# All low parts of the weight chunks on VectorE, none on GpSimd, in a two-layer encoder on eight cores

## The chip, the cores and the metric

One Trainium2 chip, eight of its cores, one program on all of them. Each core works on its own 128 rows of output; there is no exchange between cores. The metric is the device time in microseconds (us) of the slowest core. TensorE (PE) multiplies, VectorE (DVE) and ScalarE (ACT) do elementwise work, GpSimd (POOL) does a little more of it, and SyncE (SP) issues the weight transfers.

## The reference

Two sequences, of 256 and 512 tokens, go through the same two encoder layers:

```
h = rms_norm(x, attn_norm);  proj = h @ w_in              # q, k, v of two head groups
o_g = softmax attention of 8 heads, axial rope on q and k
o_d = differential attention of 4 heads (softmax 1 - lam * softmax 2), rms_norm of each head
x = x + concat(o_g, o_d) @ w_out
h = rms_norm(x, ffn_norm)
x = x + (silu(h @ w_gate) * (h @ w_up)) @ w_down          # inner width 2816
```

and a last `rms_norm`. The model width is 1024. Everything is float32.

## The kernel before

**Products of three terms.** A float32 product is made of three passes of TensorE. Each operand is split into a high part (rounded to the type `F32R`) and a low part (what is left), and `mm3` adds hi·hi, hi·lo and lo·hi in PSUM. Its three lines, L1385 to L1387, make most of TensorE's work. In layer 1 a core needs only 128 rows of its own, so every weight is used for 128 rows, once.

**Weight chunks.** All weights stream through in 184 chunks of 128 x 1024 floats (512 KB), in the order of the list `STREAM`. SP loads chunk n into a raw buffer (`w_raw`, later also parts of `x` and `stage`), ACT makes `w_hi` of it (`high`, L669), then DVE or POOL makes `w_lo = w_raw - w_hi` (`low`, L951 on DVE, L607 on POOL), then PE uses both. The split buffers number 4 before the feed-forward and 6 in it (`SPLIT_FF`): the high part of chunk n+6 waits until PE is done with chunk n. A raw buffer is free for the next transfer when its low part is made.

**Chunk numbers that the text uses.** 110 to 113 are the first column half of `w_out` of layer 1, 114 to 117 the second half. 118 to 183 are the feed-forward of layer 1: six blocks q of inner columns (five of 512, one of 256), for each the gate chunks, the up chunks and the down chunks of the block before it. A full block has 12 chunks, each of 6 matmuls over 512 columns.

**Who makes which low part.** `low_on_pool(n)` gives POOL 19 chunks: 113, 115, and each fourth of the feed-forward of layer 1 (119, 123, ... 183). DVE makes the other 165.

**The order on DVE and POOL.** There is no scheduler; each engine runs its list in the order in which it is written. On DVE, `split_beside(chunk)` puts the low parts of the chunks some places ahead beside the work of this one. Between them stand, in the output projection of layer 1, the additions to `x` (L1221), the gain-weighted halves of the row (`gained_half`, L989), which PE then transposes (L1412), and the low halves of the transposed row (L997); and in each block of the feed-forward one `gated` product (L1238), which PE transposes (L1694), and one low part of that transpose (L1250). On POOL the low parts stand behind the head norms of layer 1's attention (`head_rms`: L560, L562, L602).

Of the kernel before, what the change touches and what calls it, by code (L numbers as in the profile page):

```python
# [15 lines left out]
F32 = mybir.dt.float32  # L16
# [3 lines left out]
ALU = mybir.AluOpType  # L20
# [92 lines left out]
def wide_chunks(q):  # L113


    n = WIDE[q][2]
    turns = 1 if q else 2
    return [(kind, q, h * n // turns + i) for h in range(turns) for kind in ("wide_gate", "wide_up")
            for i in range(n // turns)]
# [4 lines left out]
STREAM = []  # L124
# [14 lines left out]
AT = {_c: _n for _n, _c in enumerate(STREAM)}  # L139
CHUNKS = len(STREAM)  # L140
# [13 lines left out]
RAW_SLOT = [_n % RAW if _n < MORE_RAW else _ring[(_n - MORE_RAW) % len(_ring)] for _n in range(CHUNKS)]  # L154
# [5 lines left out]
SPLIT_SLOT, SPLIT_BEFORE = [], []  # L160
# [7 lines left out]
SPLIT_AT, _next = [], FIRST_SPLIT  # L168
# [5 lines left out]
    SPLIT_AT.append(_now)  # L174


def low_on_pool(n):

    return STREAM[n] in (("out", 1, 0, 3), ("out", 1, 1, 1)) or STREAM[n][0] in ("wide_gate", "wide_up", "row_down") and n % 4 == 3


def group_after(j):

    return FIRST.index(j) - 1 if j in FIRST[1:] else LAST_G if j == FT - 1 else None
# [24 lines left out]
def norm_event(l, m, t):  # L209

    return (0, T + NQ[0], 2 * T + NQ[0] + NQ[1])[l] + (T if m else 0) + t
# [5 lines left out]
def build(nc, x_seq, w_in, w_out, gqa_q_norm, gqa_k_norm, lam_vectors, sub_gains, gains, w_gate_up, w_down,  # L217
          ident_c, rope_c, laminit_c, y):
    ctx = ExitStack()
    with ctx:  # L220
        def sb(name, shape, dt=F32, where=ctx):
            return where.enter_context(nc.sbuf_tensor(name, shape, dt))
# [18 lines left out]
        w_raw = [sb(f"w_raw{s}", [P, 1024])[:, :] for s in EXTRA_HT]  # L241
        w_raw = [sb(f"w_raw{s}", [P, 1024])[:, :] for s in range(RAW)] + [x[:, t, :] for t in range(1, T)] + w_raw
        w_hi = [sb(f"w_hi{s}", [P, 1024], F32R) for s in range(SPLIT)]
        w_lo = [sb(f"w_lo{s}", [P, 1024], F32R) for s in range(SPLIT)]
# [86 lines left out]
        gain_loaded = [Signal(f"gain_loaded{i}") for i in range(2)]  # L331
        w_loaded = [Signal(f"w_loaded{s}") for s in range(len(w_raw))]
        w_hi_done = Signal("w_hi_done")
        w_lo_done = [Signal("w_lo_done"), Signal("w_lo_done_pool")]
        w_used = Signal("w_used")
        pool_consts = Signal("pool_consts")
        lam_step = Signal("lam_step")
# [92 lines left out]

        def split_done(n):

            own = low_on_pool(n)
            return w_lo_done[own].sem, w_lo_done[own].at(0, sum(low_on_pool(m) == own for m in range(n)))

        def source(chunk):

            kind, *a = chunk
            if kind == "in":
                l, g, i = a  # L440
                c0, cols, k, _ = PROJ[g]
                return win[l, :, i * k:(i + 1) * k, c0:c0 + cols]
            if kind == "out":
                l, c, i = a
                return wout[l, :, 2 * i:2 * i + 2, c * COLS:(c + 1) * COLS]
            if kind in ("gate", "up"):
                c0 = a[0] * P + (FF if kind == "up" else 0)
                return wgu[0, :, :, c0:c0 + P]
            if kind == "down":
                g, c, i = a  # L450
                j = FIRST[g] + 2 * i
                return wdn[0, :, j:j + 2, c * COLS:(c + 1) * COLS]
            if kind in ("wide_gate", "wide_up"):
                q, i = a
                c0, w, _, k = WIDE[q]
                c0 += FF if kind == "wide_up" else 0
                return wgu[1, :, i * k:(i + 1) * k, c0:c0 + w]
            return wdn[1, :, a[0]:a[0] + 1, :]
# [33 lines left out]
        def _(sp):  # L492
# [3 lines left out]
            def load_weights(n):  # L496
                s = RAW_SLOT[n]
                if RAW_BEFORE[n] is not None:

                    sp.wait_ge(*split_done(RAW_BEFORE[n]))  # L500
                elif s in EXTRA_X:

                    sp.wait_ge(h_ready.sem, h_ready.at(0, norm_event(1, 0, T - 1)))
                elif s in EXTRA_HT:

                    sp.wait_ge(proj_done.sem, proj_done.at(1, len(UNITS[1]) - 1))
                elif s in EXTRA_STAGE:

                    sp.wait_ge(v2_done.sem, v2_done.at(1, len(VALUED[1]) - 1))
                src = source(STREAM[n])  # L510
                sp.dma_start(w_raw[s].rearrange("p (k c) -> p k c", k=src.shape[1]),
                             src).then_inc(w_loaded[s].sem, 16)
# [35 lines left out]
        def _(pool):  # L548
# [8 lines left out]
            def inverse_rms(l, e, sums, sums_ready, mean, mean_ready, out, out_ready, eps):  # L557

                pool.wait_ge(sums_ready.sem, sums_ready.at(l, e))
                pool.tensor_tensor(mean, sums, eps, ALU.add).then_inc(mean_ready.sem, 1)  # L560
                pool.wait_ge(mean_ready.sem, mean_ready.at(l, e))
                pool.tensor_tensor(out, mean, neg_half[:, 0:out.shape[1]], ALU.pow).then_inc(out_ready.sem, 1)  # L562

            def row_rms(l, m, t, eps=eps_col[:, 0:1]):
                e = norm_event(l, m, t)
                c = slice(e % T, e % T + 1)
                inverse_rms(0, e, ss[:, c], ss_done, ms[:, c], ms_done, rstd[:, c], rstd_done, eps)
# [33 lines left out]
                pool.wait_ge(o_taken.sem, o_taken.at(l, d))  # L601
                pool.tensor_scalar(mix[:, s, :], mix[:, s, :], orstd[:, c], None, ALU.mult).then_inc(mix_diff.sem, 1)  # L602

            def low(n):
                pool.wait_ge(w_hi_done.sem, w_hi_done.at(0, n))
                s = SPLIT_SLOT[n]
                pool.tensor_tensor(w_lo[s][:, :], w_raw[RAW_SLOT[n]], w_hi[s][:, :].bitcast(F32),  # L607
                                   ALU.subtract).then_inc(w_lo_done[1].sem, 1)

            pool.wait_ge(pool_consts.sem, 3)  # L610
            for l in range(L):
                nq = NQ[l]
# [26 lines left out]
                    pool.wait_ge(h_ready.sem, h_ready.at(0, norm_event(l, 1, nq - 1)))  # L639
                    load_gain(2 * l + 3)  # L640

            squares_beside = AT[wide_chunks(0)[1]]
            for n in range(CHUNKS):
                if low_on_pool(n):
                    low(n)
                if n == SPLIT_AT[squares_beside][-1]:
                    row_rms(1, 1, 0)

            pool.wait_ge(ss_half_done.sem, ss_half_done.at(0, 0))
            pool.tensor_tensor(ms_half[:, :], ss_half[:, :], eps_col[:, 0:1], ALU.add).then_inc(ms_half_done.sem, 1)  # L650
# [5 lines left out]
        def _(act):  # L656
# [184 lines left out]
            def act1_high(q):  # L841

                c0, w, _, _ = WIDE[q]
                act.wait_ge(act_tr.sem, act_tr.at(0, q))
                act.activation(actT1_hi[:, c0 // P:(c0 + w) // P, :],
                               bank[:, BANK_PT + q % 2, 0:w].rearrange("p (k q) -> p k q", q=P),
                               ACT.Copy).then_inc(actT_hi_done.sem, 1)
# [98 lines left out]
        def _(dve):  # L946
            def low(n):

                dve.wait_ge(w_hi_done.sem, w_hi_done.at(0, n))
                s = SPLIT_SLOT[n]  # L950
                dve.tensor_tensor(w_lo[s][:, :], w_raw[RAW_SLOT[n]], w_hi[s][:, :].bitcast(F32),  # L951
                                  ALU.subtract).then_inc(w_lo_done[0].sem, 1)

            def split_beside(*chunk):
                for n in SPLIT_AT[AT[chunk]]:
                    if not low_on_pool(n):
                        low(n)

            def normed_row(l, m, t):

# [297 lines left out]
            for l in range(L):  # L1258
# [66 lines left out]
                if nq > 1:  # L1325
                    for j in range(FT):
# [7 lines left out]
                        if g is not None and g < LAST_G:  # L1334
                            for c in range(2):
                                n = GROUPS[g] // 2
# [45 lines left out]
        def _(pe):  # L1382
# [11 lines left out]
            def split_ready(n):  # L1394
                pe.wait_ge(*split_done(n))
# [514 lines left out]
```

## Time and profile before

| | |
|---|---|
| median of 3 runs | 878.53 us (878.07 to 882.2) |
| span of the profiled execution, slowest core (core 1) | 876.9 us |
| spans of the other cores | 871.3 to 876.9 us |
| PE busy | 834.5 us (95%) |
| DVE busy | 534.7 us (61%) |
| ACT busy | 404.2 us (46%) |
| POOL busy | 141.3 us (16%) |
| the chain that ended last | PE 71%, DVE 19% of the span |

The span runs from the first to the last instruction of a core. The median is 1.6 us above the span of the profiled execution; the prediction takes this as what lies around the span. Busy shares are means over stages with different limits: the last 120 us, where POOL makes low parts, look different from the rest.

### The profile page before, as it was taken

How to read it: one execution, taken by the hardware profiler on the slowest of the kernel's cores; microseconds unless marked ns; L12 is line 12 of the kernel's file. 1: busy time of each engine (PE TensorE's matmuls, PEld its weight loads, DVE VectorE, ACT ScalarE, POOL GpSimd, SP SyncE). 2: the span in 40 equal slices, each digit the busy share in tenths (PEclk: the TensorE clock that was granted, in tenths of full speed). 3: DMA queues.
4: the chain of work that ended last, by engine and by line, in shares of the span. 5: the costliest groups of instructions: out<-in, count | busy, mean ns of one | idle time of the engine just before them, and what ended most of it. 6: DMA issues, size and time to landing. Idle time of an engine off the chain costs nothing.

```text
span 876.9 us, 12586 instructions; the slowest of 8 cores (871.3 to 876.9 us)
## 1 busy us (share of the span) xinstructions
PE 834.5 (95%) x5046; PEld 686.5 (78%) x5046; DVE 534.7 (61%) x735; ACT 404.2 (46%) x714; POOL 141.3 (16%) x173
## 2 busy tenths in 40 slices
PE   5899999998999999999999999999999998799996
PEld 4788877866788888888888888888888776578775
DVE  5657469899754543343343343343278599689994
ACT  5443329888633522222213213223155548688772
POOL 2132002137411000000000000000011000635551
PEclk9999999999999999999999999999999999999998
DMA  8833220000032733323323323323026506799970
GB/s 203 250 97 100 92 93 6 3 1 2 1 99 69 192 97 96 96 73 120 97 73 120 96 73 120 96 74 118 25 73 195 190 2 205 250 292 334 312 239 24
DMA packets 85580, 102.99 MB, mean 117 GB/s; under 512 B 3473, under 2 KB 53009, under 8 KB 85522
## 3 DMA queue, kind: packets, MB, share of 16 engines
q1 hardware_dynamic: 84944, 100.09, 36.9%
q0 software_dynamic: 576, 2.10, 0.8%
q8 instruction: 40, 0.66, 0.3%
q14 instruction: 18, 0.15, 0.1%
q10 hardware_dynamic: 2, 0.00, 0.0%
HBM read 101.65 MB, written 0.52 MB: 117 GB/s over the span
## 4 chain that ended last, share of the span: by engine, by line
PE 71%; DVE 19%; DMA 2%; ACT 2%; issue 2%; SPq 1%; POOL 1%; DVEq 0%; POOLq 0%; ACTq 0%
PE bank L1385 12%; PE bank L1387 12%; PE bank L1386 12%; PE bank L1634 9%; PE bank L1636 9%; PE bank L1635 9%; DVE w_lo L951 9%; PE bank L1490 3%; DVE neg_max L1141 3%; DMA w_raw<-in_w_in 2%; DVE probT L1162 2%; PE bank L1482 2%; DVE stage L1157 1%; PE bank L1477 1%; PE bank L1429 1%
## 5 line engine op out<-in xcount | busy, mean ns | idle before, releaser
L669 ACT ACTIVATE w_hi<-w_raw 128x1024 fp32r<-128x1024 f32 x161 | 168.4, 1058 | 308.3 <-PE bank L1636 149.9
L951 DVE TENSOR_TENSOR w_lo<-w_raw,w_hi 128x1024 fp32r<-128x1024 f32 x149 | 202.8, 1378 | 160.9 <-ACT w_hi L669 160.2
L1385 PE MATMUL bank<-w_hi,hT 128*128 128x512 f32 (+1 forms) x448 | 172.3, 385 | 2.8 <-ACT stage L744 2.4
L1387 PE MATMUL bank<-w_hi,hT 128*128 128x512 f32 (+1 forms) x448 | 168.3, 376 | 0.0
L1386 PE MATMUL bank<-w_lo,hT 128*128 128x512 f32 (+1 forms) x448 | 168.1, 375 | 0.0
L1634 PE MATMUL bank<-hT,w_hi 128*128 128x512 f32 (+1 forms) x368 | 140.0, 381 | 0.1
L1635 PE MATMUL bank<-hT,w_hi 128*128 128x512 f32 (+1 forms) x368 | 139.8, 380 | 0.0
L1636 PE MATMUL bank<-hT,w_lo 128*128 128x512 f32 (+1 forms) x368 | 139.8, 380 | 0.0
L1385 PEld LDWEIGHTS bank<-w_hi,hT 128*128 128x128 f32 x448 | 86.4, 193 | 19.0 <-ACT stage L744 2.8
L1387 PEld LDWEIGHTS bank<-w_hi,hT 128*128 128x128 f32 x448 | 85.9, 192 | 15.2
L1386 PEld LDWEIGHTS bank<-w_lo,hT 128*128 128x128 f32 x448 | 86.6, 193 | 13.8
L1385 PE MATMUL bank<-w_hi,actT_hi 128*128 128x512 f32 x220 | 85.9, 391 | 0.2 <-DVE actT_lo L1243 0.2
L1387 PE MATMUL bank<-w_hi,actT_lo 128*128 128x512 f32 x220 | 85.6, 389 | 0.0
L1386 PE MATMUL bank<-w_lo,actT_hi 128*128 128x512 f32 x220 | 85.6, 389 | 0.0
L1634 PEld LDWEIGHTS bank<-hT,w_hi 128*128 128x128 f32 x368 | 69.2, 188 | 13.3 <-DVE hT L997 0.4
L1635 PEld LDWEIGHTS bank<-hT,w_hi 128*128 128x128 f32 x368 | 69.2, 188 | 13.2
L1636 PEld LDWEIGHTS bank<-hT,w_lo 128*128 128x128 f32 x368 | 69.2, 188 | 13.1
L560 POOL TENSOR_TENSOR ms<-ss,eps_col 128x1 f32<-128x1 f32 x13 | 2.7, 204 | 411.8 <-ACT junk L686 411.8
L1490 PEld LDWEIGHTS bank<-v,probT 128*128 128x128 f16 x1200 | 51.1, 99 | 15.3 <-issue 6.9
L1490 PE MATMUL bank<-v,probT 128*128 128x64 bf16 (+1 forms) x1200 | 56.7, 203 | 4.7 <-DVE probT L1162 3.8
L1256 DVE TENSOR_TENSOR x<-x,bank 128x512 f32<-128x512 f32 x48 | 32.7, 685 | 44.7 <-PE bank L1387 44.7
L765 ACT ACTIVATE stage<-bank,neg_max 128x512 f32<-128x512 f32 x80 | 54.3, 688 | 8.5 <-DVE neg_max L1141 8.4
(122 smaller groups left out, 1029.0 us busy)
## 6 DMA issues: line engine op xcount, KB each, us to landing
w_raw<-in_w_gate_up SPq DMA_DIRECT2D x75, 512.0 KB, 4.8
w_raw<-in_w_down SPq DMA_DIRECT2D x37, 512.0 KB, 4.8
w_raw<-in_w_in SPq DMA_DIRECT2D x36, 512.0 KB, 4.5
w_raw<-in_w_out SPq DMA_DIRECT2D x13, 512.0 KB, 3.8
stage<-in_w_gate_up SPq DMA_DIRECT2D x7, 512.0 KB, 7.0
x<-in_w_gate_up SPq DMA_DIRECT2D x6, 512.0 KB, 7.0
x<-in_w_down SPq DMA_DIRECT2D x6, 512.0 KB, 9.4
x<-in_x_seq SPq DMA_DIRECT2D x4, 512.0 KB, 8.2
```

What stands on the lines that cost most here:

```text
L669: act.activation(w_hi[SPLIT_SLOT[n]][:, :], w_raw[RAW_SLOT[n]], ACT.Copy).then_inc(w_hi_done.sem, 1)
L765: act.activation(prob[:, b, h, :], bank[:, 2 * b + h, :], ACT.Exp, bias=neg_max[:, b, h:h + 1], accum_out=row_sum[:, e % ROWS, h:h + 1]).t ...
L951: dve.tensor_tensor(w_lo[s][:, :], w_raw[RAW_SLOT[n]], w_hi[s][:, :].bitcast(F32), ALU.subtract).then_inc(w_lo_done[0].sem, 1)
L1141: dve.tensor_reduce(neg_max[:, b, :], bank[:, 2 * b:2 * b + 2, :], AX.X, ALU.max, negate=True).then_inc(max_done.sem, 1)
L1256: dve.tensor_tensor(xs, xs, bank[:, down_bank(g, c, t), :], ALU.add).then_inc(down_added.sem, 1)
L1385: pe.matmul(out, a_hi, b_hi, start=first, stop=False)
L1386: pe.matmul(out, a_hi, b_lo, start=False, stop=False)
L1387: return pe.matmul(out, a_lo, b_hi, start=False, stop=last)
L1490: last = pe.matmul(out, probT[:, b, a, k, :], v[i][:, k, vcol:vcol + width], start=(k, a, i) == terms[0], stop=(k, a, i) == terms[-1])
L1634: pe.matmul(o, hi[:, k, :], a_hi, start=k == 0, stop=False)
L1635: pe.matmul(o, hi[:, k, :], a_lo, start=False, stop=False)
L1636: last = pe.matmul(o, lo[:, k, :], a_hi, start=False, stop=k == KT - 1)
```

## The change

POOL makes no low parts any more. DVE makes all 184, each at the place in its list at which its neighbours stand. One semaphore counts them all, in chunk order.

```diff
-def low_on_pool(n):
-    return STREAM[n] in (("out", 1, 0, 3), ("out", 1, 1, 1)) or STREAM[n][0] in ("wide_gate", "wide_up", "row_down") and n % 4 == 3
...
-        w_lo_done = [Signal("w_lo_done"), Signal("w_lo_done_pool")]
+        w_lo_done = Signal("w_lo_done")
...
         def split_done(n):
-            own = low_on_pool(n)
-            return w_lo_done[own].sem, w_lo_done[own].at(0, sum(low_on_pool(m) == own for m in range(n)))
+            return w_lo_done.sem, w_lo_done.at(0, n)
...
-            def low(n):
-                pool.wait_ge(w_hi_done.sem, w_hi_done.at(0, n))
-                s = SPLIT_SLOT[n]
-                pool.tensor_tensor(w_lo[s][:, :], w_raw[RAW_SLOT[n]], w_hi[s][:, :].bitcast(F32),
-                                   ALU.subtract).then_inc(w_lo_done[1].sem, 1)
...
-            squares_beside = AT[wide_chunks(0)[1]]
-            for n in range(CHUNKS):
-                if low_on_pool(n):
-                    low(n)
-                if n == SPLIT_AT[squares_beside][-1]:
-                    row_rms(1, 1, 0)
+            row_rms(1, 1, 0)
...
             def split_beside(*chunk):
                 for n in SPLIT_AT[AT[chunk]]:
-                    if not low_on_pool(n):
-                        low(n)
+                    low(n)
```

DVE's list in the output projection of layer 1, before, from the last probabilities of the attention on. The number in `w_lo0` is that of the split buffer; the low parts are of chunks 114, 116, 117, 118, 120 and 121.

```order
L1162 SCALAR_TENSOR_TENSOR probT<-bank,map_scale,probT 128x512
L1175 SCALAR_TENSOR_TENSOR hT<-bank,sub_gain,hT 128x128 x3
L951 TENSOR_TENSOR w_lo0<-x,w_hi0 128x1024
L951 TENSOR_TENSOR w_lo2<-w_raw9,w_hi2 128x1024
L1221 TENSOR_TENSOR x<-x,bank 128x512
L951 TENSOR_TENSOR w_lo3<-w_raw10,w_hi3 128x1024
L951 TENSOR_TENSOR w_lo4<-w_raw11,w_hi4 128x1024
L989 TENSOR_TENSOR stage<-x,gain 128x512
L951 TENSOR_TENSOR w_lo0<-w_raw13,w_hi0 128x1024
L951 TENSOR_TENSOR w_lo1<-w_raw14,w_hi1 128x1024
L997 TENSOR_TENSOR hT<-bank,hT 128x512
```

The same place of the changed kernel, whose line numbers are some 18 lower.

```order
L1144 SCALAR_TENSOR_TENSOR probT<-bank,map_scale,probT 128x512
L934 TENSOR_TENSOR w_lo3<-x,w_hi3 128x1024
L1157 SCALAR_TENSOR_TENSOR hT<-bank,sub_gain,hT 128x128 x3
L934 TENSOR_TENSOR w_lo0<-x,w_hi0 128x1024
L934 TENSOR_TENSOR w_lo1<-x,w_hi1 128x1024
L934 TENSOR_TENSOR w_lo2<-w_raw9,w_hi2 128x1024
L1203 TENSOR_TENSOR x<-x,bank 128x512
L934 TENSOR_TENSOR w_lo3<-w_raw10,w_hi3 128x1024
L934 TENSOR_TENSOR w_lo4<-w_raw11,w_hi4 128x1024
L934 TENSOR_TENSOR w_lo5<-w_raw12,w_hi5 128x1024
L971 TENSOR_TENSOR stage<-x,gain 128x512
```

Three low parts have come in: that of chunk 113 ahead of the three mixed rows (`hT`, `sub_gain`), those of 115 and 119 ahead of the first half of the gained row (`stage<-x,gain`).

DVE's list around the last full `gated` product, before: the low parts of chunks 174, 176, 177 and 178 stand ahead of it.

```order
L951 TENSOR_TENSOR w_lo0<-stage,w_hi0 128x1024
L951 TENSOR_TENSOR w_lo2<-w_raw0,w_hi2 128x1024
L951 TENSOR_TENSOR w_lo3<-w_raw1,w_hi3 128x1024
L951 TENSOR_TENSOR w_lo4<-w_raw2,w_hi4 128x1024
L1238 SCALAR_TENSOR_TENSOR gated<-bank,rstd,silu 128x512
L951 TENSOR_TENSOR w_lo0<-w_raw4,w_hi0 128x1024
L1250 TENSOR_TENSOR actT_lo<-bank,actT_hi 128x512
```

The same place of the changed kernel.

```order
L934 TENSOR_TENSOR w_lo0<-stage,w_hi0 128x1024
L934 TENSOR_TENSOR w_lo1<-w_raw5,w_hi1 128x1024
L934 TENSOR_TENSOR w_lo2<-w_raw0,w_hi2 128x1024
L934 TENSOR_TENSOR w_lo3<-w_raw1,w_hi3 128x1024
L934 TENSOR_TENSOR w_lo4<-w_raw2,w_hi4 128x1024
L934 TENSOR_TENSOR w_lo5<-w_raw3,w_hi5 128x1024
L1220 SCALAR_TENSOR_TENSOR gated<-bank,rstd,silu 128x512
L934 TENSOR_TENSOR w_lo0<-w_raw4,w_hi0 128x1024
L1232 TENSOR_TENSOR actT_lo<-bank,actT_hi 128x512
```

The low parts of 175 and 179 have come in, the latter directly ahead of `gated`.

## Rows read from the trace of the kernel before

**Rows 1.** Cores: span, mean granted TensorE clock.

```profile
core 0: 871.4 us, clock 0.997
core 1: 876.9 us, clock 0.988
```

**Rows 2.** Chain of waits, core 1, 757 to 858 us: shares by line.

```profile
by line: DVE w_lo L951 73.5%; issue 6.9%; DVE gated L1238 3.4%; DVE stage L989 2.8%; DVE actT_lo L1250 2.4%; PE bank L1387 2.3%; ACT w_hi L669 2.1%; PE bank L1385 1.8%; PE bank L1386 1.8%; DVE x L1221 0.7%; PE bank L1694 0.7%; PE bank L1412
```

**Rows 3.** Busy time by stretch: engines, then granted clock, DMA share, GB/s.

```profile
790.00:800.00 10.00, 10.00 (x46) 8.28 (x45) 10.00 (x7) 8.35 (x9) 5.29 (x2) 1.00 1.01 336
850.00:860.00 10.00, 6.96 (x44) 6.44 (x43) 9.09 (x7) 4.71 (x5) 2.60 (x1) 0.83 0.01 2
```

**Rows 4.** L951 in 300 to 690 us: shortest/median/longest in ns.

```profile
L951 DVE TENSOR_TENSOR w_lo<-w_raw,w_hi x73: 1217/1225/1227, 302.2 to 687.7; 128x1024 fp32r<-128x1024 f32 x73
```

**Rows 5.** Timeline of DVE, a feed-forward block: start, duration, instruction.

```profile
798.37 1.21 DVE L951 TENSOR_TENSOR w_lo<-stage,w_hi 128x1024 fp32r<-128x1024 f32 x1
...
800.64 3.42 DVE L951 TENSOR_TENSOR w_lo<-w_raw,w_hi 128x1024 fp32r<-128x1024 f32 x1
803.98 0.74 DVE L1238 SCALAR_TENSOR_TENSOR gated<-bank,rstd,silu 128x512 f32<-128x512 f32 x1
```

**Rows 6.** Timeline of POOL: chunks 143 and 179.

```profile
800.39 2.59 POOL L607 TENSOR_TENSOR w_lo<-w_raw,w_hi 128x1024 fp32r<-128x1024 f32 x1 [3.03 <-ACT w_hi L669]
...
852.92 2.60 POOL L607 TENSOR_TENSOR w_lo<-w_raw,w_hi 128x1024 fp32r<-128x1024 f32 x1 [2.98 <-ACT w_hi L669]
```

**Rows 7.** L951 in 640 to 877 us: count, busy us, mean ns, idle before.

```profile
L951 DVE TENSOR_TENSOR w_lo<-w_raw,w_hi 128x1024 fp32r<-128x1024 f32 x56 | 89.4, 1630 | 8.0 <-ACT w_hi L669 7.5
```

**Rows 8.** Timeline of DVE, output projection: chunk 114, first gained half.

```profile
756.10 1.52 DVE L951 TENSOR_TENSOR w_lo<-x,w_hi 128x1024 fp32r<-128x1024 f32 x1 [0.59 <-ACT w_hi L669]
...
765.91 0.68 DVE L989 TENSOR_TENSOR stage<-x,gain 128x512 f32<-128x512 f32 x1
```

**Rows 9.** Timeline of PE, output projection: row halves transposed (L1412).

```profile
762.57 0.39 PE L1387 MATMUL bank<-w_hi,hT 128*128 128x512 f32 x1
766.64 0.66 PE L1412 MATMUL bank<-ident,stage 128*128 128x128 f32 x4 [3.69 <-DVE stage L989]
...
773.48 0.65 PE L1412 MATMUL bank<-ident,stage 128*128 128x128 f32 x4
```

**Rows 10.** Timeline of PE, feed-forward of layer 1, core 1.

```profile
803.53 0.39 PE L1387 MATMUL bank<-w_hi,hT 128*128 128x512 f32 x1
...
804.21 0.39 PE L1387 MATMUL bank<-w_hi,hT 128*128 128x512 f32 x1
804.78 0.66 PE L1694 MATMUL bank<-ident,gated 128*128 128x128 f32 x4 [0.18 <-DVE gated L1238]
...
822.31 0.66 PE L1694 MATMUL bank<-ident,gated 128*128 128x128 f32 x4 [0.49 <-DVE gated L1238]
...
854.00 0.28 PE L1387 MATMUL bank<-w_hi,hT 128*128 128x256 f32 x1
857.32 1.12 PE L1694 MATMUL bank<-ident,gated 128*128 128x128 f32 x4 [3.04 <-DVE gated L1238]
...
866.01 0.38 PE L1694 MATMUL bank<-ident,gated 128*128 128x128 f32 x2
```

**Rows 11.** The same on core 0, whose times are 4 us earlier.

```profile
853.09 0.66 PE L1694 MATMUL bank<-ident,gated 128*128 128x128 f32 x4 [3.02 <-DVE gated L1238]
...
860.57 0.38 PE L1694 MATMUL bank<-ident,gated 128*128 128x128 f32 x2
```

**Rows 12.** Timeline of POOL: head norms of layer 1.

```profile
744.87 1.04 POOL L562 TENSOR_TENSOR orstd<-oms,neg_half 128x1 f32<-128x1 f32 x1
...
747.73 0.57 POOL L562 TENSOR_TENSOR orstd<-oms,neg_half 128x1 f32<-128x1 f32 x1
```

**Rows 13.** Timeline of DVE beside the first of these.

```profile
744.75 0.75 DVE L1157 SCALAR_TENSOR_TENSOR stage<-stage,ratio 128x512 f32<-128x512 f32 x1
```

**Rows 14.** DMA, issues of 834.6 to 835.3 us: KB, us to landing.

```profile
w_raw<-in_w_down SPq DMA_DIRECT2D x2, 512.0 KB, 10.9
```

More of the change, by code:

```diff
@@ L951, in low @@
                 dve.tensor_tensor(w_lo[s][:, :], w_raw[RAW_SLOT[n]], w_hi[s][:, :].bitcast(F32),
-                                  ALU.subtract).then_inc(w_lo_done[0].sem, 1)
+                                  ALU.subtract).then_inc(w_lo_done.sem, 1)
             def split_beside(*chunk):
                 for n in SPLIT_AT[AT[chunk]]:
-                    if not low_on_pool(n):
-                        low(n)
+                    low(n)
             def normed_row(l, m, t):
```

## The prediction

> **What bounds the kernel now.** Begin with the cores: core 1 is one of the two slowest, and core 0, 5.5 us shorter, has the higher clock [rows 1]; all that follows is core 1. The page's mean of 61% for DVE hides the stage in question, so read the stretches next: from 790 to 800 us both DVE and PE are busy 10.00 of 10 us, and from 850 to 860 PE falls to 6.96 [rows 3]. Which of two full engines holds the other? The chain of waits from 757 to 858 us says DVE's low parts, 73.5%, while PE's three matmul lines have under 7% together [rows 2].
>
> Then why is DVE full? A low part takes 1217 to 1227 ns in all 73 cases of 300 to 690 us, where POOL makes none [rows 4]. In the feed-forward of layer 1 the mean is 1630 ns [rows 7], and the timeline shows two kinds: some of 1.21 us, others of 3.42 [rows 5]. The long one at 800.64 ends at 804.06. POOL's own low part runs from 800.39 to 802.98 [rows 6], and 802.98 plus 1.14 is 804.1. So DVE did nothing until POOL was done and then took its usual time. (1.14 and not 1.225, because a successor starts 0.08 us before the shown end: 803.98 against 804.06 [rows 5].) A low part on POOL thus spares DVE 1.14 us and can cost it 2.3.
>
> PE is only just held. Its 512-column matmuls start 0.227 us apart (803.53 to 804.21, three of them) although each is shown with 0.39 [rows 10]. A wait before a transpose is therefore the shown idle plus 0.16. The waits are for `gated` and for the gained half of the row: 3.69 us idle at 766.64 [rows 9], 0.18 at 804.78, 0.49 at 822.31 (and once more, the same, 17.5 us later), 3.04 at 857.32 [rows 10]. Between them PE goes at its own pace, so these waits are nearly all that can be won.
>
> **What moves.** 19 low parts go from POOL to DVE. DVE's price for each is taken from the undisturbed row, 1.14 us back to back, since nothing else on POOL is long after the change. Bounds: 1.14 and, if the long times had another cause, the mean of 1.63 [rows 7]. The lower value is nearest, because 3.42 is explained by POOL's end to within 0.1 us, and short ones stand in the same block. A full block of 12 chunks then takes DVE 12 x 1.14 + 2 x 0.74 = 15.2 us (`gated` with 0.74 [rows 5], the low part of its transpose taken as no longer). PE's period from 804.78 to 822.31 is 17.53 [rows 10], and 16.9 without its wait. DVE has 1.7 us to spare, and PE becomes the bound.
>
> Now the places, in order.
>
> *The last head norm.* The low part of chunk 113 now stands on DVE while POOL works on the head norms, on which the output projection waits. One of POOL's tiny operations took 1.04 us at 744.87 and its like 0.57 at 747.73 [rows 12]; beside the long one DVE was in an instruction with two SBUF inputs until 745.50 [rows 13]. So the two engines hold each other up, in either direction. The loss is between 0 and one low part, 1.14; I take 0.6.
>
> *First half of the row.* From the low part of 114 at 756.10 to the gained half at 765.91 DVE's queue takes 9.81 us [rows 8]. Afterwards it holds six low parts and one addition of a shape like that half (0.68): 6 x 1.14 + 0.68 = 7.5. That is 2.3 less, with the 0.6 above 1.7: PE transposes at 764.9, not 766.64, still waiting some 2 us.
>
> *Second half.* From 766.64 to 773.48 are 6.84 us [rows 9]. Afterwards DVE needs two low parts and one half of `hT` (0.7), 3.0 us; then PE has two chunks, 12 x 0.227 = 2.7, while DVE does one low part, one addition and the second gained half, 1.14 + 0.68 + 0.68 = 2.5, beside it. That is 5.7, a gain of 1.1. Both halves: 2.8. What is late next is the clock: PE still waits here, and such waits are followed by stretches at 1.2 GHz (0.83 mean granted after the 3.04 wait [rows 3, 10]). I take 0.6 off for that: 2.2 us. Bounds: 0.6 (a full low part lost above, 1.1 more at the low clock) and 3.4 (neither loss).
>
> *The three short waits* before a transpose: 0.18 + 0.16, and twice 0.49 + 0.16 [rows 10]: 1.6 us, all of it, since DVE is ahead by then.
>
> *The wait before the last full transpose.* `gated` now stands behind the low part of chunk 179. Its high part is there when POOL starts at 852.92 [rows 6]; 852.92 + 1.14 + 0.74 = 854.8, against 857.32. PE's last matmul ahead started at 854.00 [rows 10], so it waits some 0.6 us instead of 3.2. Gain 2.5.
>
> *The clock behind that wait.* From that transpose to the next core 1 needs 866.01 - 857.32 = 8.69 us [rows 10], core 0 for the same work 860.57 - 853.09 = 7.48 [rows 11]. Core 1's granted clock falls there [rows 3]. With a wait of 0.6 I expect no fall: after the waits of up to 0.65 the next transpose is no later than the matmuls make it. Gain 1.2, bounds 0 and 1.2.
>
> Sum: 2.2 + 1.6 + 2.5 + 1.2 = 7.5 us. The profiled span was 876.9, so 869.4; the median of the runs is 1.6 above that span, so **871.0 us**, 0.9% faster. The last low part (183) now stands ahead of the last small `gated` product, which costs nothing as long as PE's three chunks behind 857 us (4 us of matmuls) cover one low part of 1.14; without that cover it would cost 1.14.
>
> **Rivals.** *DVE stays the bound and the kernel is slower.* Should the long low parts be due to something that stays, say the full transfer queues of the same stretch (DMA share 1.01 [rows 3]), each costs the mean, 1.63: 12 x 1.63 + 1.48 = 21.0 us a block against 17.5, over 5.5 blocks of 12 chunks 19 us, so 898 us. It decides from 1.34 us per low part on ((17.53 - 1.48) / 12). Against it: low parts of 1.2 us in the very same blocks. The Trainium skill, Perfetto Trace Analysis, "Optimizing Scalar/DVE Operations", says that with VectorE saturated it can pay to give some of its work to ScalarE or even GpSimd, and in the same breath that GpSimd shares a read port with it; by its first half, taking 17 low parts of the feed-forward back at 1.225 us would cost 21 us, 899. The trace sides with the second half. Chance 0.05.
>
> *The gain is hidden.* PE is busy 10.00 of 10 us in the blocks [rows 3]; if its waits reappear under another name (ScalarE's high part, which needs PE's buffer), only the 1.6 us of short waits are won: 877. For it: six split buffers are a short lead. Against: PE's starts show no wait other than those listed. Chance 0.06.
>
> *The weights do not come faster.* The transfers of chunks 179 and 180, issued from 834.6 on, took 10.9 us to land, so about 845.7 [rows 14]; POOL could start on 179 at 852.92 [rows 6], which leaves some 6 us after its high part. PE will be 3.8 us earlier there (2.2 + 1.6), so the transfers still cover it, with 2 us left. If they slip by more, the 3.7 us behind that place are lost: 874.8. The Trainium skill, SBUF — State Buffer, "A bandwidth-pool intuition that's wrong (but worth ruling out)", says that HBM is almost always the bottleneck end to end; by it nothing would be gained, 878.5. The chain, which has no transfer among its lines [rows 2], speaks against that here. Chance 0.05.
>
> **How the numbers follow.** My forecast has 0.84. Its own bounds: all upper values give 3.4 + 1.6 + 2.5 + 1.2 = 8.7, 869.8 us, and 868 if the slowest core loses one more stretch at the low clock; all lower ones 0.6 + 1.6 + 2.5 + 0 = 4.7, 873.8. The range 868 to 875 takes in these and the transfers' rival, and leaves out the other two, 0.11, and some of the edges. Half a per cent is about what a measurement of this kernel can tell from none: faster by more is below 874.1, which is the forecast, 0.84; within it are the hidden gain and the late weights, 0.11; slower is DVE as the bound, 0.05.
>
> **What would show it.** Low parts on DVE all of 1.2 us up to the end, none of 3.4. DVE busy about 9 of 10 us in the blocks, with idle ended by ScalarE's high parts. PE's transposes of `gated` 16.9 us apart with no idle named `gated`; the wait before the last full one under 1 us, and 7.5 us from there to the next. A head norm on POOL of about 1.1 us near 753. I am wrong if low parts stay longer than 1.34 us, if a high part waits for a transfer, or if PE shows a new wait in the blocks.

## The result, and the profile of the changed kernel

| | before | changed |
|---|---|---|
| median | 878.36 us (4 runs, 878.07 to 882.2) | 869.54 us (4 runs, 868.70 to 871.41) |
| ratio | | 0.9874, interval 0.9843 to 0.9905 |
| profiled execution | 876.9 us span | 868.7 us, span 866.9 |
| DVE busy | 534.7 us (61%) | 526.2 us (61%) |
| POOL busy | 141.3 us (16%) | 89.8 us (10%) |

By the medians the changed kernel is 8.8 us (1.0%) faster; 7.5 us (0.9%) were forecast. The ratio on record, 0.9874, is a larger gain than the 0.990 of the medians, but its interval holds both. The ratios and medians below leave out executions in which the cores of a die ran at a visibly lower clock than the rest; one experiment's profiled execution was such a one, and only its times are used.

The cores stand closer together than those of [rows 1].

```profile
core 4: 866.9 us, clock 0.997
core 7: 862.0 us, clock 0.997
```

The chain of waits of core 4, 757 to 850 us, shares by line. It answers to [rows 2]; L1367 to L1369 are the three matmul lines, L934 is DVE's low part.

```profile
by line: PE bank L1367 28.1%; PE bank L1369 27.8%; PE bank L1368 27.7%; DVE w_lo L934 8.2%; PE bank L1676 2.6%; issue 2.0%; ACT w_hi L652 1.2%; DVE gated L1220 0.8%; DVE hT L979 0.7%; DVE stage L971 0.6%; DVE x L1203 0.6%; PE bank L1394 0.5
```

DVE's low parts fell from 73.5% to 8.2%, and the matmuls took their place. The stretches that answer to [rows 3] (busy PE, PEld, DVE, ACT, POOL; granted clock; DMA share; GB/s):

```profile
790.00:800.00 10.00, 10.00 (x47) 8.24 (x46) 9.71 (x10) 7.71 (x8) 0.00 (x0) 1.00 0.98 293
840.00:850.00 10.00, 9.46 (x60) 8.41 (x59) 8.94 (x9) 6.93 (x8) 0.00 (x0) 1.00 0.52 186
```

PE is full in the first stretch and busy 9.46 of 10 us in the second, where it had fallen to 6.96; DVE is no longer quite full, and no clock below 1.00 is left here. All low parts of 640 to 867 us by tile (shortest/median/longest in ns, first and last start), where [rows 7] had a mean of 1630:

```profile
L934 DVE TENSOR_TENSOR w_lo<-w_raw,w_hi x67: 1216/1223/1227, 654.9 to 848.2; 128x1024 fp32r<-128x1024 f32 x67
L934 DVE TENSOR_TENSOR w_lo<-x,w_hi x15: 1218/1225/1226, 750.2 to 853.1; 128x1024 fp32r<-128x1024 f32 x15
L934 DVE TENSOR_TENSOR w_lo<-stage,w_hi x8: 1218/1221/1227, 766.0 to 839.5; 128x1024 fp32r<-128x1024 f32 x8
```

None of the 90 is longer than 1.23 us: the 3.42 us of [rows 5] are gone. PE's transposes, first of the row halves (beside [rows 9]), then of five of the six `gated` products (beside [rows 10]):

```profile
763.23 0.66 PE L1394 MATMUL bank<-ident,stage 128*128 128x128 f32 x4 [2.48 <-DVE stage L971]
768.95 0.60 PE L1394 MATMUL bank<-ident,stage 128*128 128x128 f32 x4
783.02 0.60 PE L1676 MATMUL bank<-ident,gated 128*128 128x128 f32 x4
799.83 0.60 PE L1676 MATMUL bank<-ident,gated 128*128 128x128 f32 x4
816.62 0.60 PE L1676 MATMUL bank<-ident,gated 128*128 128x128 f32 x4
...
848.36 0.66 PE L1676 MATMUL bank<-ident,gated 128*128 128x128 f32 x4 [0.54 <-DVE gated L1220]
855.83 0.38 PE L1676 MATMUL bank<-ident,gated 128*128 128x128 f32 x2
```

The wait of 3.69 us became 2.48, the waits of 0.18 and 0.49 are gone, 3.04 became 0.54, and from the last full transpose to the small one core 4 needs 7.47 us, as core 0 did before [rows 11].

**Place by place.** The time of the slowest core varies with which core a stretch at the low clock (1.2 GHz) hits, so the terms are better read between fixed points of each core's trace. M is the transpose of the last mixed row, H1 and H2 those of the row halves, G1 to G5 those of the full `gated` products, G6 that of the small one, E PE's last matmul; "head" is from POOL's `orstd` of the last head but one to M. Each number is from start to start, the mean of the eight cores of the one profiled execution, in us; G6 to E takes 4.1 us in every kernel and has no column. (On core 4 above, H1 to H2 is 768.95 - 763.23 = 5.72.) The letters name the experiments below.

| kernel | head | M-H1 | H1-H2 | H2-G1 | G1-G4 | G4-G5 | G5-G6 | M to E |
|---|---|---|---|---|---|---|---|---|
| before | 3.43 | 12.41 | 7.15 | 14.12 | 52.22 | 17.49 | 8.73 | 116.22 |
| changed | 3.91 | 10.10 | 5.78 | 14.09 | 50.41 | 14.94 | 7.48 | 106.89 |
| A first four | 3.91 | 10.09 | 5.87 | 14.09 | 52.21 | 17.49 | 8.35 | 112.21 |
| B last fifteen | 3.44 | 12.41 | 7.13 | 14.12 | 50.40 | 14.93 | 7.48 | 110.59 |
| C POOL reads | 3.91 | 10.02 | 5.77 | 15.40 | 58.14 | 19.38 | 9.23 | 122.05 |
| D POOL writes | 3.91 | 10.01 | 5.78 | 14.09 | 50.41 | 14.94 | 7.48 | 106.81 |
| E 113 later | 3.44 | 9.99 | 5.80 | 14.09 | 50.41 | 14.94 | 7.48 | 106.80 |
| F gated first | 3.91 | 10.06 | 5.74 | 14.09 | 50.41 | 14.24 | 7.42 | 106.06 |
| G gain first | 3.91 | 8.16 | 4.98 | 17.92 | 50.42 | 14.94 | 7.48 | 108.00 |
| H all three | 3.44 | 7.74 | 5.02 | 17.71 | 50.42 | 14.23 | 7.42 | 106.65 |
| J gain first, mended, with E and F | 3.43 | 7.73 | 5.02 | 14.69 | 50.42 | 14.23 | 7.42 | 103.62 |
| K the same without E and F | 3.91 | 8.06 | 4.95 | 14.68 | 50.41 | 16.21 | 8.31 | 106.72 |
| changed, again, beside K | 3.91 | 10.02 | 5.80 | 14.09 | 50.41 | 14.94 | 7.48 | 106.83 |

From M to E the change saved 116.22 - 106.89 = 9.3 us; the head lost 0.5. The sum, 8.8, is what the medians give. On another chip the changed kernel was measured again beside K: the ratio was 0.9914 (0.9884 to 0.9944), the medians 870.9 us against 879.7 us, again 8.8 us.

### The profile page after: what moved, and what is told of

The parts are those of the page before. It is cut to its first block, busy times and chain, and to the rows that moved or that the text cites. A ratio compares the mean times of both kernels' runs of the same rounds, so it can differ in the third digit from the quotient of the medians.

```text
span 866.9 us, 12586 instructions; the slowest of 8 cores (862.0 to 866.9 us)
## 1 busy us (share of the span) xinstructions
PE 829.2 (96%) x5046; PEld 683.3 (79%) x5046; DVE 526.2 (61%) x754; ACT 403.8 (47%) x714; POOL 89.8 (10%) x154
## 4 chain that ended last, share of the span: by engine, by line
PE 80%; DVE 11%; DMA 2%; ACT 2%; issue 2%; SPq 1%; POOL 1%; DVEq 0%; POOLq 0%; ACTq 0%
PE bank L1367 15%; PE bank L1369 15%; PE bank L1368 14%; PE bank L1616 9%; PE bank L1618 9%; PE bank L1617 9%; PE bank L1472 3%; DVE neg_max L1123 2%; DMA w_raw<-in_w_in 2%; PE bank L1464 2%; DVE probT L1144 2%; PE bank L1459 2%; DVE stage L1139 1%; DVE w_lo L934 1%; PE bank L1411 1%
## 5 line engine op out<-in xcount | busy, mean ns | idle before, releaser
L934 DVE TENSOR_TENSOR w_lo<-w_raw,w_hi 128x1024 fp32r<-128x1024 f32 x161 | 194.6, 1224 | 161.1 <-ACT w_hi L652 159.0
L1367 PE MATMUL bank<-w_hi,hT 128*128 128x512 f32 (+1 forms) x448 | 170.4, 380 | 3.1 <-ACT stage L727 1.9
L1369 PE MATMUL bank<-w_hi,hT 128*128 128x512 f32 (+1 forms) x448 | 167.4, 374 | 0.0
L1367 PEld LDWEIGHTS bank<-w_hi,hT 128*128 128x128 f32 x448 | 85.4, 191 | 18.8 <-ACT stage L727 2.3
L1369 PEld LDWEIGHTS bank<-w_hi,hT 128*128 128x128 f32 x448 | 85.3, 190 | 14.9
L1367 PE MATMUL bank<-w_hi,actT_hi 128*128 128x512 f32 x220 | 85.9, 391 | 0.2 <-DVE actT_lo L1225 0.2
L1369 PE MATMUL bank<-w_hi,actT_lo 128*128 128x512 f32 x220 | 85.6, 389 | 0.0
L1123 DVE TENSOR_REDUCE neg_max<-bank 128x2 f32<-128x1024 f32 x40 | 48.4, 1214 | 0.9 <-PE bank L1459 0.9
```

Source lines behind the costliest of these rows:

```text
L1123: dve.tensor_reduce(neg_max[:, b, :], bank[:, 2 * b:2 * b + 2, :], AX.X, ALU.max, negate=True).then_inc(max_done.sem, 1)
L1367: pe.matmul(out, a_hi, b_hi, start=first, stop=False)
L1369: return pe.matmul(out, a_lo, b_hi, start=False, stop=last)
```

## The experiments

The theory is that of the prediction: POOL's instructions that read SBUF and DVE's instructions with two inputs from there shut each other out, and what is won is won at the five places of the sum. Rivals: DVE is just overloaded by count, the transfers bind, or the clock explains it.

**A and B: the change in two parts.** A gives only chunks 113, 115, 119 and 123 to DVE, B only the other fifteen (both are edits of the kernel before).

```diff
 def low_on_pool(n):
-    return STREAM[n] in (("out", 1, 0, 3), ("out", 1, 1, 1)) or STREAM[n][0] in ("wide_gate", "wide_up", "row_down") and n % 4 == 3
+    return n >= 127 and n % 4 == 3        # A
+    return n in (113, 115, 119, 123)      # B
```

> Only the low parts of chunks 113, 115, 119 and 123 go to VectorE; the 15 later ones (127, 131, ... 183) stay on GpSimd. Theory (the two engines hold each other, and each place gains by itself): the output projection gains as in the changed kernel, some 3.2 us after the 0.5 us that the moved low part of 113 costs GpSimd's head norm; the waits for the gated product (0.2, 0.5, 0.5 and 3.0 us idle) and the stretch at 1.2 GHz behind the last stay; about 875.2 us. Rival (the gain is given back): as TensorE runs into the feed-forward earlier, VectorE is later for it there, the waits for the gated product grow by as much, and the time is that of before, 878.4. Rival (the early gain is the whole gain): 869.5, as the changed kernel.

> The other part alone: chunks 113, 115, 119, 123 stay on GpSimd, the 15 later ones go to VectorE. Theory: the stretch from the last mixed row to the second row transpose stays at about 12.4 + 7.2 us; the gated transposes come 16.8 us apart; the wait before the last full one is under 1 us and no low clock follows it: 1.8 + 2.5 + 1.3 = 5.6 us, about 872.8. With the part before, 3.2 + 5.6 = 8.8, the whole change. Rival (the two are not additive): 878.4 or 869.5.

A: ratio 0.9968 (0.9949 to 0.9986), median 876.8 us. B: 0.9947 (0.9923 to 0.9972), median 874.6 us. The kernel before had 879.7 us beside them. What PE waited for in 757 to 866 us, core 0 of A and then core 0 of B (us in total, times, longest):

```profile
PE bank L1694 <- DVE gated L1238: 4.2, 4, 3.0
PE bank L1412 <- DVE stage L989: 2.5, 1, 2.5
```

```profile
PE bank L1412 <- DVE stage L989: 3.6, 1, 3.6
PE bank L1694 <- DVE gated L1238: 0.5, 1, 0.5
```

A cures the wait for the gained half and leaves those for `gated`; B does the reverse. From M to E, A saves 4.0 and loses 0.5 at the head, B saves 5.6: together 9.6 - 0.5, against 9.3 - 0.5 for the whole. Of A's 4.0, 3.6 are won up to H2. The other 0.4 stand at G5 to G6, where the wait ahead of G5 was as before (3.0 us) but the low clock followed it on five cores of eight and not on seven: nothing in A's edit accounts for that, so it is taken as chance, and without it the two parts make 9.2. The places are independent, as a sum of terms needs.

**C and D: POOL works beside the low parts, reading or only writing.** Both are the changed kernel, with work on POOL at the fifteen places from chunk 127 on, whose result nothing uses: C subtracts one constant tile from itself (two inputs from SBUF), D sets the same tile twice.

```diff
             row_rms(1, 1, 0)
+            for i, n in enumerate(range(127, CHUNKS, 4)):
+                pool.wait_ge(w_hi_done.sem, w_hi_done.at(0, n))
+                pool.tensor_tensor(rope_g[:, :, :, :], rope[:, :, :, :], rope[:, :, :, :],   # C
+                                   ALU.subtract).then_inc(beside.sem, 1)
+                pool.wait_ge(beside.sem, i + 1)
+                for k in range(2):                                                           # D, in place of the last three lines
+                    pool.memset(rope_g[:, :, :, :], 0.0).then_inc(beside.sem, 1)
+                    pool.wait_ge(beside.sem, 2 * i + k + 1)
```

> The changed kernel, and beside it GpSimd subtracts a constant table from itself (128 x 1024, two inputs in SBUF, into a table that nobody reads any more) at the 15 places at which it made low parts from chunk 127 on. No result of it is used. Theory (a GpSimd instruction that reads SBUF and a VectorE instruction with two inputs there hold each other): each of the 15 holds VectorE for about 2.3 us, low parts of 3.4 us are back beside those of 1.2, a block takes VectorE 15.2 + 3 x 2.3 = 22 us instead of 16.8, and 5 blocks make 26 us: about 895 us. Rival (the long low parts of before came of the transfers or of the data path of the chunks, not of GpSimd's reads): 869.5 us and low parts of 1.2.

> The changed kernel, and GpSimd writes zeros (two memsets of 128 x 1024 floats, no input) at the same 15 places into the same unused table. Theory, narrow form (what collides is the reading): low parts stay at 1.2 us, 869.5 us. Theory, wide form (any long GpSimd instruction in SBUF holds VectorE): low parts lengthened by the memsets' time, 880 us or more.

C: ratio 1.0062 (1.0033 to 1.0091), slower than before, 885.3 us in the median. D: 0.9906 (0.9871 to 0.9942), and in the table no different from the changed kernel. DVE makes the same 184 low parts in both. C, core 6: the chain from 790 to 860 us, then POOL's and DVE's timeline around one subtraction.

```profile
by line: DVE w_lo L940 93.6%; issue 3.2%; DVE gated L1226 2.8%; DVE actT_lo L1238 2.6%; DVEq L1225 0.2%
```

```profile
798.07 2.45 POOL L634 TENSOR_TENSOR rope_g<-rope 128x1024 f32<-128x1024 f32 x1 [2.66 <-ACT w_hi L658]
```

```profile
798.68 5.18 DVE L940 TENSOR_TENSOR w_lo<-w_raw,w_hi 128x1024 fp32r<-128x1024 f32 x3
803.79 0.74 DVE L1226 SCALAR_TENSOR_TENSOR gated<-bank,rstd,silu 128x512 f32<-128x512 f32 x1
```

POOL ends at 798.07 + 2.45 = 800.52; three low parts at 1.14 from there end at 803.94, and the rows show 798.68 + 5.18 = 803.86. So the first of the three waited for all of POOL's rest, 1.8 us, and then ran as always. The next subtraction, on the same core, met `actT_lo`:

```profile
806.97 2.72 POOL L634 TENSOR_TENSOR rope_g<-rope 128x1024 f32<-128x1024 f32 x1 [6.45 <-ACT w_hi L658]
```

```profile
807.85 0.68 DVE L1238 TENSOR_TENSOR actT_lo<-bank,actT_hi 128x512 fp32r<-128x512 f32 x1
```

D, core 0: two settings of 128x1024 from 800.62 on, and DVE beside them.

```profile
800.62 1.97 POOL L635 MEMSET rope_g<- 128x1024 f32 x2 [3.46 <-ACT w_hi L658]
```

```profile
799.17 2.58 DVE L940 TENSOR_TENSOR w_lo<-w_raw,w_hi 128x1024 fp32r<-128x1024 f32 x2
801.68 0.74 DVE L1226 SCALAR_TENSOR_TENSOR gated<-bank,rstd,silu 128x512 f32<-128x512 f32 x1
802.34 3.50 DVE L940 TENSOR_TENSOR w_lo<-w_raw,w_hi 128x1024 fp32r<-128x1024 f32 x3
```

There DVE keeps its pace: the next five low parts take 2.58 and 3.50 us. Nothing was held by POOL being busy with writes alone; what collides here is POOL's reading. The direction and the mechanism of C were right, its size was not: a subtraction shuts DVE out for 1.8 us and not 2.3, and one of three in a block falls partly beside `actT_lo` (one input from PSUM), which kept its 0.68 us. A block became 19.4 us long instead of the 22.1 that 15.2 + 3 x 2.3 gave. The Trainium skill, SBUF — State Buffer, "Who interferes with whom", says that a VectorE instruction with two inputs from SBUF contends with a GpSimd instruction that reads SBUF and not with one that only writes it; C and D agree, with low parts up to 2.92 us in the one and 1.22 us in the mean in the other.

**E: the head norm.** In DVE's list of the changed kernel the low part of chunk 113 goes two steps back, behind the head norms.

```diff
-                    if e == steps(l) + (0 if l else 2):
+                    if e == steps(l) + 2:
                         split_beside("out", l, 0, 0)
```

> The changed kernel with one low part moved on VectorE: that of chunk 113 stands behind two of the three mixed rows instead of ahead of them, where VectorE waits for ScalarE anyway. Theory: the head norm before the last on GpSimd is not held any more (its scaling takes 0.6 us, not 1.69), the last mixed row is transposed 0.5 us earlier, and nothing else moves: 0.5 us, 869.0, which the total can hardly show but the distance from GpSimd's last norm but one to that transpose can (3.9 us to 3.4). Rival (the low part is as much in the way at its new place): 3.4 us there, but the stretch from that transpose to the first row transpose grows by 0.5 or more.

Ratio 0.9868 (0.9848 to 0.9889), by itself not to be told from 0.9874; the table shows the 0.5 us at the head, 3.91 to 3.44. The row behind it, first in the changed kernel (core 4; `L596` scales a head on POOL, and DVE's low part of 113 runs from 750.17, 1.23 us), then in E:

```profile
750.11 1.69 POOL L596 TENSOR_SCALAR mix<-mix,orstd 128x128 f32<-128x128 f32 x1
```

```profile
750.97 0.61 POOL L596 TENSOR_SCALAR mix<-mix,orstd 128x128 f32<-128x128 f32 x1
```

A POOL operation of 0.61 us is held for the length of a low part, so the shutting out goes both ways.

**F: the last full gated product.** In the changed kernel each `gated` product goes ahead of the low parts beside the first gate chunk.

```diff
                         for i, chunk in enumerate(wide_chunks(q)):
+                            if q and i == 0:
+                                gate_up(l, q - 1, (q - 1) % 2, WIDE[q - 1][1])
                             split_beside(*chunk)
                             if q == 0 and i == 1:
                                 transposed_low(l, 1, 0, [1])
-                            if q and i == 0:
-                                gate_up(l, q - 1, (q - 1) % 2, WIDE[q - 1][1])
```

> The changed kernel with the gated product ahead of one more low part in each block of layer 1's feed-forward. Theory: the wait that is left before the last full transpose of the gated product, 0.5 us idle, goes: that block takes 14.3 us, not 14.94, the others stay at 16.8; 0.6 us in all, about 868.9, hardly visible in the total. Rival: the low part behind it is late, and the block keeps its 14.94.

Ratio 0.9866 (0.9841 to 0.9892), and from M to E 0.8 us less, all of it between G4 and G6. The transposes G5 and G6 (core 4) show no idle at all:

```profile
847.17 0.60 PE L1676 MATMUL bank<-ident,gated 128*128 128x128 f32 x4
854.59 0.38 PE L1676 MATMUL bank<-ident,gated 128*128 128x128 f32 x2
```

**G and H: the gained halves first.** The 2.48 us that PE still waits for the first half could go if each gained half stood directly behind its addition. G does that; H is E, F and G in one.

```diff
                     gained_half(0)
-                    split_beside("out", l, 1, 1)
-                    split_beside("out", l, 1, 2)
+                    ahead = SPLIT_AT[AT["out", l, 1, 0]]
+                    for n in ahead[:2]:
+                        low(n)
                     transposed_low(l, 1, 0, [0])
-                    split_beside("out", l, 1, 3)
+                    for n in ahead[2:]:
+                        low(n)
                     add_out(l, 1, 0)
                     gained_half(1)
+                    for i in range(1, 4):
+                        split_beside("out", l, 1, i)
```

(`split_beside("out", l, 1, 0)` no longer stands ahead of these lines, and ScalarE's high half of the row moves one place up.)

> The changed kernel with VectorE's list in the output projection in another order: each gained half directly behind the addition that it needs, the low parts of 117 and later behind it. Theory (these two waits of TensorE are VectorE's queue, not the transfers or ScalarE): the wait of 2.5 us before the first row transpose goes, that of 0.8 behind it shrinks to some 0.3, 3 us in all; from the last mixed row to the second row transpose 12.9 us, not 15.9; about 866.5. Rival (the low parts that are now behind are late in their turn): less than 1 us.

> The three before in one kernel. If they are additive, 0.5 + 3.0 + 0.6 = 4.1 us below the changed kernel: about 865.4.

G: ratio 0.9908 (0.9882 to 0.9935). H: 0.989 (0.987 to 0.9911). Neither is better than the changed kernel: 2.7 us are won up to H2, and 3.8 are given back from H2 to G1. G, core 4, PE and then DVE:

```profile
771.97 0.50 PE L1371 MATMUL bank<-w_hi,hT 128*128 128x512 f32 x1 [2.05 <-DVE hT L979]
```

```profile
765.55 2.35 DVE L934 TENSOR_TENSOR w_lo<-w_raw,w_hi 128x1024 fp32r<-128x1024 f32 x2
767.82 2.35 DVE L934 TENSOR_TENSOR w_lo<-stage,w_hi 128x1024 fp32r<-128x1024 f32 x2
770.09 1.22 DVE L934 TENSOR_TENSOR w_lo<-w_raw,w_hi 128x1024 fp32r<-128x1024 f32 x1
771.23 0.69 DVE L979 TENSOR_TENSOR hT<-bank,hT 128x512 fp32r<-128x512 f32 x1
```

The second low half of the row (`hT`, at 771.23) now stands behind five low parts, and PE, at H2 since 766.1, runs out of work ahead of it. In H, H2 to G1 takes 16.9 us on the four cores without a stretch at the low clock there, 18.5 on the four with one: a wait of 2.05 us costs its own length and, on half of the cores, 1.6 us of clock. My theory for G failed.

**J: the same order, mended, with E and F.** One line moves: the second low half of the row goes behind two low parts instead of five.

```diff
                     for i in range(1, 4):
                         split_beside("out", l, 1, i)
+                        if i == 2:
+                            transposed_low(l, 1, 0, [1])
...
                             split_beside(*chunk)
-                            if q == 0 and i == 1:
-                                transposed_low(l, 1, 0, [1])
```

Beside it ran E and F in one.

> The changed kernel with two small moves in VectorE's list: the low part of chunk 113 behind the head norms, and each gated product ahead of the low parts beside the first gate chunk. If the two moves are independent, their savings add: 0.5 us at the head norm and 0.8 us from the transpose of the fourth full gated product to TensorE's end, so 1.3 us under the changed kernel, about 868.2 us; the time from the last mixed row's transpose to TensorE's end is 106.0 us as with the second move alone. Rival: the earlier row halves push the weights into a transfer that lands late; then a high part waits for its chunk and the sum is under 0.8 us.

> As the run beside it, and in addition each gained half directly behind its addition, but with the second low half of the transposed row moved from behind the low part of chunk 124 to directly behind that of 121. Theory: what the earlier try of this order gave back (3.8 us behind the second transpose) was one new wait of 2.05 us for that low half and the clock that fell behind it, and nothing else. Then this run has no wait for it, no fall of the clock, 14.1 us from the second half's transpose to the first gated one, and the 2.7 us stay: 865.5 us, 103.3 us from the last mixed row to TensorE's end. Rival: the other delayed low parts (those of 118 to 122, or the transfers that they release) are the next wait; then that stretch stays over 15.5 us and the time is 867 us or more.

E and F in one: 0.9905 (0.9873 to 0.9937), 866.7 to 872.7 us, not the 868.2 in the median (870.4). Its mean span over the cores is 863.8 us, against 865.2 of the changed kernel, so the 1.3 us may be there; the slowest core hides them, since in four of its six runs one core stood 5 to 9 us above the mean of the others, at a lower mean clock.

J: 0.9849 (0.982 to 0.9878), 864.2 to 868.5 us, mean span 861.1. H2 to G1 fell from 17.71 in H to 14.69, so the new wait and the clock behind it were what had been given back, all but 0.6 us (14.09 in the changed kernel). From M to E 2.4 us stay (106.06 in F against 103.62). On core 4 the row halves are transposed without any idle:

```profile
759.27 0.60 PE L1398 MATMUL bank<-ident,stage 128*128 128x128 f32 x4
764.38 0.60 PE L1398 MATMUL bank<-ident,stage 128*128 128x128 f32 x4
```

J is the fastest kernel here, 1.5% under before and some 4 us under the changed one by mean span (861.1 against 865.2, though on another chip; 3.8 by the table).

**K: the mended order without E and F.**

> The changed kernel with only the mended order of the gained halves, without the two other moves. Theory: the three moves are independent, so it saves what the three together saved less the 0.5 of the head norm and the 0.7 of the last gated product: 106.9 us from the last mixed row to TensorE's end become 104.8 us, with 14.9 us for the last full gated transpose as in the changed kernel, and the mean span over the cores is 2.1 us under that of the changed kernel beside it. Rival: the gain of the earlier halves needs the earlier start behind the head norm; then 105.5 us or more.

> The changed kernel itself, as a measure for the run beside it: 869.5 us, mean span over the cores 865.2 us, 106.9 us from the last mixed row to TensorE's end.

K: 0.9905 (0.9865 to 0.9945), with mean spans of 864.4 to 866.3 us in three runs; the changed kernel beside it 0.9914, 864.8 to 866.1 in eight and 869.0 in a ninth. The 2.1 us were not seen. The table says where they went: up to G1 K is 2.2 us ahead (27.69 against 29.91), and from G4 to G6 it gives back 2.1 (24.52 against 22.42). Core 0 of K, PE at G5, then ScalarE ahead of it:

```profile
850.50 0.90 PE L1680 MATMUL bank<-ident,gated 128*128 128x128 f32 x3 [3.88 <-DVE gated L1220]
```

```profile
842.95 1.06 ACT L652 ACTIVATE w_hi<-w_raw 128x1024 fp32r<-128x1024 f32 x1 [1.20 <-DMA w_raw<-in_w_gate_up]
844.56 1.06 ACT L652 ACTIVATE w_hi<-w_raw 128x1024 fp32r<-128x1024 f32 x1 [0.56 <-DMA w_raw<-in_w_down]
847.47 1.06 ACT L652 ACTIVATE w_hi<-w_raw 128x1024 fp32r<-128x1024 f32 x1 [1.85 <-DMA w_raw<-in_w_down]
```

Here high parts wait for their transfers, on all eight cores (in J one did, for 0.2 us on core 4): this is the weights' rival of the prediction. `gated` stands behind the low parts of these chunks, so it waits with them. In the changed kernel no high part of 757 to 860 us waits for a transfer, only for PE (ScalarE's waits there, core 4):

```profile
ACT w_hi L652 <- PE bank L1369: 10.4, 30, 1.4
```

From a transfer's landing to the start of its high part, chunk 180 had 5.2 to 7.4 us on the cores before, 1.8 to 5.0 in the changed kernel, 0.1 to 2.2 in J and 0.02 in K. In the table, from the head to G4, the changed kernel is 5.0 us ahead of the one before, K 7.3 and J 8.0: five microseconds earlier the weights are still in time, seven to eight earlier hardly or not. J is ahead of K and yet was not held up. Two things differ: in J `gated` stands ahead of the late low parts, and J ran on another chip than K, where the changed kernel beside K had only 1.0 to 3.0 us left for chunk 180. Which of the two counts was not tried.

## Why the direction was right, and which step failed

**The mechanism held.** No low part is longer than 1.23 us, the chain went from DVE to PE, the gated transposes are 16.8 us apart (16.9 forecast) with no idle, and G5 waits 0.54 us (0.6) and is 7.47 us ahead of G6 (7.5). C and D show that it is POOL's reading that collides with DVE's instructions of two inputs from SBUF. The rival in which DVE stays the bound is what C makes of the kernel: there the low parts of 770 to 870 us on core 6 average 1454 to 1589 ns, by tile, and the kernel is slower than before. It did not come true, because the cause went with POOL's low parts. The rival of a hidden gain did not come either: from H2 on, the only wait of PE that the profile lists, on every core, is the 0.5 us ahead of G5.

**The sum was 1.3 us too small, and the largest part of that is one term.** Place by place, forecast against the mean of the cores:

- Both row halves, 2.2 forecast, 3.2 measured (2.3 + 1.4 - 0.5). The head lost 0.5 (0.6 forecast), though on the scaling of a head (1.69 us for 0.61) and not on `orstd`, as I had put it. The first half gave 2.3 in the mean, the number worked out; DVE's queue from the low part of 114 to the gained half took 7.41 us on core 4 (755.07 to 762.48; 7.5 forecast). The second half gave 1.4 and not 1.1: I had started from core 1's 6.84 us, and the mean of the cores before was 7.15. On core 1 itself it fell to 5.73, by 1.1 as worked.

  The step that failed is the 0.6 us taken off for the low clock behind the wait that stays. I let each remaining wait be followed by a slow stretch, and of eight cores only core 5 shows one between H1 and H2. There H1 to H2 takes 6.12 us, against 5.72 to 5.75 on the others. Core 5's two stretches around it, with the columns of the stretches above:

```profile
758.00:762.00 4.00, 1.54 (x7) 1.12 (x7) 4.00 (x5) 1.34 (x2) 0.00 (x0) 0.84 0.98 280
762.00:766.00 4.00, 4.00 (x15) 3.17 (x14) 3.96 (x5) 2.71 (x4) 0.00 (x0) 0.74 0.96 295
```

  So the term was worth 0.4 us on one core of eight, 0.05 in the mean, not 0.6. On cores 2 and 4 no low clock shows from M to H2. On the other five it fell right behind M, ahead of the wait, and the wait, 1.2 to 1.5 us there and 2.5 on cores 2, 4 and 5, took up most of it: M to H1 is 10.0 to 10.9 us on these five, 9.9 on the other three. That is 0.2 us in the mean which I had not counted, so it is in part luck that the first half came out at 2.3; without it, it would have been 2.5.

  The other traces agree. In the seven with this order behind M (the changed kernel twice, A, C, D, E and F), 16 cores have the wait of 2.5 us, and nine of them show the stretch behind it, for 0.3 to 0.5 us; of the 40 cores with 1.2 to 1.6 us none does. What decides between the nine and the seven stays open.
- The three short waits, 1.6 forecast, 1.8 measured (52.22 - 50.41).
- The wait ahead of G5, 2.5 forecast, 2.55 measured. A and B show that it belongs to the last fifteen chunks.
- The clock behind it, 1.2 forecast, 1.25 measured.

The transfers still covered the earlier start, with 1.8 to 5.0 us left for chunk 180 where I had worked out 2. K shows how near that rival was: on its chip, two microseconds more, and it takes what is won.

The total of 871.0 us is 1.5 us above the median of the first measurement; against their own kernel before, both measurements give 8.8 us in the medians, where 7.5 were forecast. In ratios, the forecast is 0.9914 (871.0 / 878.53): the first interval, up to 0.9905, just leaves it out, the second (0.9884 to 0.9944) holds it. The totals alone hardly tell a miss of this size; the table can.

## What to carry to other kernels

When an engine shows long and short durations of one instruction, look at what its neighbour ran in that time: if the long ones end a fixed time after the neighbour's end, work that was shared out to that neighbour can cost more than it takes away. After such a wait is removed, put next in the queue what the waiting engine needs next; H and J differ by where one half of a row stands in DVE's list, and by 3 us. And before each further gain, read how long the weights have landed when they are used: of more than 5 us two steps left nothing.

## What the runs showed of the hardware

A 128x1024 subtraction on POOL held DVE's next low part for 1.8 us, and settings of the same tile, 0.96 us each, held nothing (C, D). A 128x128 scaling on POOL grew from 0.61 to 1.69 us beside one low part on DVE. A wait of PE of 2.0 to 2.1 us was followed by a low clock on four cores of eight in H, at 1.6 us each, and on five in G; one of 2.5 us on nine of 16; one of 3.0 us ahead of G5 on seven of eight before and five of eight in A. The length of a wait alone did not tell whether the clock falls.
